# A pre-pass with its small tables made on GpSimd between loads, bf16 turning, and row factors from token rows

### What is the reference?

```python
def _rmsnorm(x, g):
    xf = x.astype(jnp.float32)
    y = xf * lax.rsqrt(jnp.mean(xf * xf, axis=-1, keepdims=True) + EPS)
    return (y * g.astype(jnp.float32)).astype(x.dtype)
...
    dt = jnp.exp(log_dt.astype(f32))[:, None]
    abar = jnp.exp(lam * dt)
    bbar = ((abar - 1.0) / lam)[..., None] * bmat
...
    hn = _rmsnorm(x, norm_mix_g)
    z = hn @ w_in
    b_a, c_a, h_a, u_b, gate_a, gate_b = jnp.split(z, SPLITS, axis=-1)
    conv_out, new_conv_buf = _causal_dwconv(c_a * h_a, conv_buf, conv_a_w)
    out_a = b_a * conv_out
    y_b, new_re, new_im = _ssm_mixer(u_b.reshape(bsz, t, SSM_G, SSM_H), ...)
    y_b = jax.nn.gelu(y_b.reshape(bsz, t, W_B)).astype(x.dtype)
    out_b = y_b * jax.nn.sigmoid(y_b @ glu_w + glu_b)
    merged = jax.nn.sigmoid(gate_a) * (out_a @ proj_a) + jax.nn.sigmoid(gate_b) * (out_b @ proj_b)
    x = x + merged @ w_out
    up = _rmsnorm(x, norm_ffn_g) @ w_up
    up, new_ffn_buf = _causal_dwconv(up, ffn_buf, ffn_conv_w)
    g, v = jnp.split(up + ffn_conv_b, 2, axis=-1)
    x = x + (jax.nn.silu(g) * v) @ w_down
```

### Which lines change?

GpSimd makes the powers, the factors G, the W3 tables and the turns RT in short parts, one part after the loads of each block, and half of the decay table's products; VectorE scales WU instead of ScalarE; ScalarE makes all decay sizes before the first turn. XK has four buffers and its first loads come earlier. The sums (contract, horner) of two blocks come one block after their states, which begin at block 7. The units turn EA by a bf16 identity from a bf16 copy EB, and the KT product is done as 32x32 pieces at the four column positions. Tile 0's factors come from six more token rows in XT (squared on ScalarE, spread over the partitions by a diagonal times ones), so its rows are read once, into buffers of their own. The first weight slab is loaded at block 41. The last contract comes after the first mixer block; in the mixer, one SSM output, one activation, the stores of y and the final additions are placed elsewhere.

```diff
-NXK = 3
+NXK = 4
 NXT = 2
+NST = 6
...
-    for b in range(4, NBL):
+    for b in range(7, NBL):
         STATES[b] = list(range(done, min(b, done + 2)))
...
+    SUMS = {b + 1: [q // 2 for q in STATES[b] if q % 2] for b in STATES}
+    UNIT0 = 11
...
+    STAT0 = 20
...
+    def stats_of(b):
+        out = [b + 1] if b + 1 < NBL else []
+        return out + [NBL + b - STAT0] if 0 <= b - STAT0 < NST else out
+    STATS = [0, 1, 2, 3, 4, 5, 6] + [q for b in range(6, NBL) for q in stats_of(b)]
+    XTPOS = {q: n for n, q in enumerate(STATS)}
...
+    SPREAD0 = 37
+    ROW0 = 40
+    ROWS = [(0, 0), (1, 0)] + [(0, ck) for ck in range(1, 8)] + [(1, ck) for ck in range(1, 8)]
     PPC = lambda n: (PP[:, n, :], PP[:, n + 1, :])
...
+        def store_turns(hf):
+            e.wait_ge(*at('turn', ('half', hf)))
+            for j in range(4):
+                e.dma_start(out=d_ssmr[4 * hf + j].rearrange("p (a r c) -> p a r c", a=2, r=4),
+                            in_=RT[:, :, 4 * j:4 * j + 4, :]).then_inc(*up('st_ssmr', 4 * hf + j, 16))
...
+        def rows_0(ks):
+            n = cols(0)
+            for k in ks:
+                if k >= 3:
+                    e.wait_ge(*at('hn', (0, k - 3)))
+                else:
+                    e.wait_ge(*at('tab', ('EA', 7, 1)))
...
-                if j == 1 and i:
-                    for q in range(4):
-                        store_y(i - 1, q)
+                if j >= 1 and j < 5 and i:
+                    store_y(i - 1, j - 1)
...
+        def powers():
+            e.wait_ge(*at('ld_lam', 0))
+            e.wait_ge(*at('dt', 0))
+            tt(x, lr, dt, MUL)
...
+            for k in range(1, 8):
+                cmul(G[k], pw[k], G[0], ('g', k))
+                if k % 3 == 1:
+                    yield
+            for ri in range(2):
+                follow()
...
+        def turns():
+            e.wait_ge(*at('recip', 'rho'))
+            for a in range(2):
...
+            for hf in range(2):
+                rows = slice(16 * hf, 16 * hf + 16)
+                if hf:
+                    e.wait_ge(*at('st_ssmr', 3))
+                follow()
+                link('pow', e.memset(RT[:, 0, :, 0:1], 1.0))
+                follow()
+                link('pow', e.memset(RT[:, 1, :, 0:1], 0.0))
...
+                for u in pwr:
+                    m = min(n, NCHMAX - n)
+                    bc = [a[:, rows].unsqueeze(2).to_broadcast([128, 16, m]) for a in u]
+                    v1, v2 = [a[:, 0:16 * m].rearrange("p (a c) -> p a c", c=m) for a in RV]
+                    i_r, i_i = RT[:, 0, :, 0:m], RT[:, 1, :, 0:m]
+                    tt(v1, i_r, bc[0], MUL)
+                    tt(v2, i_i, bc[1], MUL)
+                    tt(RT[:, 0, :, n:n + m], v1, v2, SUB)
+                    tt(v1, i_r, bc[1], MUL)
+                    tt(v2, i_i, bc[0], MUL)
+                    tt(RT[:, 1, :, n:n + m], v1, v2, ADD)
+                    n += m
+                    if n in (4, 16, 32, 64):
...
+        def decay_im(ck):
+            for b in range(2):
+                s = 2 * ck + b
+                o = TBL[:, b, 4 * ck:4 * ck + 4, :].rearrange("p q (g r c) -> p (q g) r c", g=2, r=2)
+                v = lambda a: a[:].rearrange("p (g c) -> p g c", c=64)
+                e.wait_ge(*at('tmg', s))
+                e.wait_ge(*at('tsin', s))
+                e.tensor_tensor(out=o[:, :, 1, :], in0=v(MG[s]), in1=v(FR[s % 4]), op=MUL).then_inc(*up('tim', s))
...
+        for b in range(3):
+            load_xk(b)
+        e.wait_ge(*at('lamg', 'th'))
+        e.wait_ge(*at('ld_cst', 0))
+        for a, ck in ROWS:
+            row(a, ck)
+        load_xt(0)
+        load_xt(1)
+        load_xk(3)
+        work = itertools.chain(powers(), out_of_states(), turns())
+        for ck in range(4):
+            decay_im(ck)
+            next(work, None)
+        nxt = 2
+        for b in range(NBL):
+            if b + NXK < NBL:
+                load_xk(b + NXK)
+            upto = len(STATS) if b + 3 >= NBL else XTPOS[b + 3] + 1
+            while nxt < upto:
+                load_xt(nxt)
+                nxt += 1
+            if b == ROW0 + 1:
+                for _ in work:
+                    pass
+                tables_done(e)
+                e.dma_start(out=WR[0][:, 0:FILL[0]], in_=d_wf[0][:, 0:FILL[0]]).then_inc(*up('w0', 0, 16))
+            if b < 4:
+                decay_im(4 + b)
+            next(work, None)
+        e.wait_ge(*at('hn', (0, 15)))
+        e.wait_ge(*at('ss', STATS[-1]))
         for i in range(NT):
             for q in range(NSLAB):
                 use = i * NSLAB + q
+                if use == 0:
...
-                    e.matmul(p[:, sl], ea[:, 0, sl], CA[:, 0, sc], start=True, stop=False)
-                    ins = e.matmul(p[:, sl], ea[:, 1, sl], CA[:, 1, sc], start=False, stop=True)
+                    for ri in range(2):
+                        for c in range(4):
+                            o = 128 * j + 32 * c
+                            ins = e.matmul(p[32 * c:32 * c + 32, 32 * j:32 * j + 32], EA[hf][:, ri, o:o + 32],
+                                           CA[:, ri, 512 * hf + o:512 * hf + o + 32], start=j == 0 and ri == 0,
+                                           stop=j == 3 and ri == 1, tile_position=(0, 32 * c), skip_group_check=True)
             else:
                 p = hold(3, [('w1copy', (k, hf, w))])
+                e.wait_ge(*at('eb', (k, hf)))
                 for j in range(4):
-                    ins = e.matmul(p[:, 128 * j:128 * j + 128], ea[:, 0 if w == 're' else 1, 128 * j:128 * j + 128],
-                                   cst[:, 128:256], start=True, stop=True)
+                    ins = e.matmul(p[:, 128 * j:128 * j + 128], EB[hf][:, 0 if w == 're' else 1, 128 * j:128 * j + 128],
+                                   IDB[:], start=True, stop=True)
             ins.then_inc(*up('ptab', (k, hf, w)))
...
-        def square_row(k, w):
-            h = cols(0) // 2
-            e.wait_ge(*at('sqn', (0, k)))
-            if k == 0:
-                hold(3, [('rs', (0, 'half', w))])
-            e.matmul(PS[:, 3, 0:h], ONES[:], HN[:, k, w * h:w * h + h], start=k == 0, stop=k == 15).then_inc(
-                *up('sqsum', (0, 'half', w, k)))
...
+        def spread_rows(w):
+            p = hold(3, [('rstd', (0, 'row', w))])
+            for q in (range(4) if w == 0 else range(4, NST)):
+                m = min(128, cols(0) - 128 * q)
+                e.wait_ge(*at('dg', q))
+                e.matmul(p[:, q % 4 * 128:q % 4 * 128 + m], ONF[:], DG[q % 4][:, 0:m], start=True, stop=True).then_inc(
+                    *up('sprow', q))
...
+            for ph in SUMS.get(b, []):
+                contract(ph)
...
-            while STATES.get(b) and 2 * phase + 1 < STATES[b][0] + (2 if b == NBL else 0):
-                contract(phase)
-                phase += 1
-            if b == NBL - 5:
-                for k in range(16):
-                    square_row(k, 0)
-            if b == NBL - 4:
-                for k in range(16):
-                    square_row(k, 1)
-        assert phase == NBL // 2
...
+                    if i == 0:
+                        for ph in SUMS[NBL + 1]:
+                            contract(ph)
...
             gate_a(1, 2)
             proj_a(1, 1)
+            ssm_out(i, 6, 0)
             ssm_out(i, 7, 3)
...
-        def scale_wu(kt):
-            e.wait_ge(*at('wuf%d' % (kt % 4), kt))
-            if kt == 0:
-                e.wait_ge(*at('ld_prm', 0))
-            act(WU[:, kt, :], WUF[kt % 4][:], AF.Identity, scale=prm[:, kt:kt + 1]).then_inc(*up('wu', kt))
...
+        def token_squares(q):
+            n = XTPOS[q]
+            e.wait_ge(*at('xt%d' % (n % NXT), q))
+            e.activation(out=XT[n % NXT][:], in_=XT[n % NXT][:], func=AF.Square, scale=D ** -0.5,
+                         accum_out=SS[:, q:q + 1]).then_inc(*up('ss', q))
...
+        def narrow(k, hf):
+            e.wait_ge(*at('tab', ('EA', k, hf)))
+            if k:
+                e.wait_ge(*at('ptab', (k - 1, hf, 'im')))
+            else:
+                e.wait_ge(*at('tbl', ('re', 15)))
+                e.wait_ge(*at('tim', 15))
+            act(EB[hf][:], EA[hf][:], AF.Copy).then_inc(*up('eb', (k, hf)))
...
+        def factor_row(w):
+            c0, c1 = (0, 512) if w == 0 else (512, cols(0))
+            e.wait_ge(*at('sprow', 3 if w == 0 else NST - 1))
+            if w == 0:
+                e.wait_ge(*at('pow', ('g', 7)))
+            act(RSTD[:, c0:c1], PS[:, 3, 0:c1 - c0], AF.Copy).then_inc(*up('rstd', (0, 'row', w)))
...
+        for ck in range(8):
+            decay_size(ck)
+        decay_turn(0)
+        decay_turn(1)
+        token_squares(0)
+        decay_turn(2)
+        token_squares(1)
+        decay_turn(3)
+        token_squares(2)
...
-            if b >= NBL - 11 and b < NBL - 5:
-                for k in range(3 * (b - NBL + 11), min(16, 3 * (b - NBL + 11) + 3)):
```

(191 more changed lines are left out.)

456 lines of the change are left out of this document (207 added, 249 removed).

### What did one profiled run look like?

How to read it: one execution, slowest core, us unless ns; L and a number is a source line. 1 busy time by engine, 2 the same in 40 slices (tenths; PEclk the granted TensorE clock), 3 DMA queues, 4 the chain that set the end, 5 groups by cost and what they waited for, 6 DMA issues and landing times.

```text
span 4266.8 us, 76724 instructions; the slowest of 8 cores (4250.0 to 4266.8 us)
## 1 busy us (share of the span) xinstructions
PE 4006.8 (94%) x30304; PEld 2549.0 (60%) x30304; DVE 1951.9 (46%) x4154; ACT 1028.6 (24%) x1373; POOL 324.6 (8%) x528
## 2 busy tenths in 40 slices
PE   4679996999999999998999999999988999999997
PEld 1345544666666666665666666666555666666664
DVE  5565524641146662145411466622564113777601
ACT  7334450111132221111111322211111113333200
POOL 4034310000000000000000000000000000000000
PEclk8789998999999999999999999999999999999998
DMA  4556796675655657886756555577756555555554
GB/s 124 107 124 133 134 183 155 157 171 108 119 111 108 113 105 149 163 188 160 171 108 120 111 107 113 105 151 168 191 122 167 113 105 104 106 112 110 105 104 108
DMA packets 112512, 556.04 MB, mean 130 GB/s; under 512 B 17376, under 2 KB 36256, under 8 KB 78368
## 3 DMA queue, kind: packets, MB, share of 16 engines
q0 software_dynamic: 47952, 415.26, 53.1%
q1 hardware_dynamic: 64208, 135.88, 9.7%
HBM read 935.20 MB, written 31.13 MB: 226 GB/s over the span
## 4 chain that ended last, share of the span: by engine, by line
PE 80%; DVE 9%; DMA 6%; issue 2%; ACT 2%; DVEq 0%; SPq 0%; ACTq 0%; POOL 0%; POOLq 0%
PE PS L758 71%; PE PS L614 5%; DMA XS<-xT 3%; DMA PK<-ssmw 1%; DVE PRD L1366 1%; PE PS L771 1%; PE PS L665 1%; DVE X L1617 1%; PE PS L806 1%; PE PS L631 1%; DMA WUF<-wu 1%; DVE EA L1178 1%; DVE QR L1434 0%; DVE T L1178 0%; PE PS L788 0%
## 5 line engine op out<-in xcount | busy, mean ns | idle before, releaser
L758 PE MATMUL PS<-HN,WR 128*128 128x352 bf16 (+1 forms) x14592 | 2226.8, 314 | 10.8 <-DVE YB L1560 9.2
L758 PEld LDWEIGHTS PS<-HN,WR 128*128 128x128 bf16 x14592 | 1426.3, 98 | 783.5 <-issue 15.3
L758 PE MATMUL PS<-ACTB,WR 128*128 128x352 bf16 (+1 forms) x4224 | 644.0, 314 | 3.1 <-DVE X L1646 3.1
L758 PEld LDWEIGHTS PS<-ACTB,WR 128*128 128x128 bf16 x4224 | 413.8, 98 | 225.9 <-issue 3.4
L892 ACT ACTIVATE TF<-RAW,prm_s 128x704 f32<-128x704 f32 (+1 forms) x352 | 283.2, 828 | 738.9 <-DVE STO L1687 563.7
L1646 DVE TENSOR_TENSOR X<-PS,X 128x704 f32<-128x704 f32 (+1 forms) x96 | 85.9, 896 | 678.4 <-PE PS L758 678.4
L593 POOL DMA_DIRECT2D WR<-wf x237 | 125.0, 528 | 3451.4 <-PE PS L758 3402.1
L614 PE MATMUL PS<-WU,XK 128*128 128x512 bf16 x1440 | 340.3, 392 | 29.9 <-DMA XK<-xk 25.4
L1696 DVE SCALAR_TENSOR_TENSOR TF<-RAW,prm_s,TF 128x704 f32<-128x704 f32 (+1 forms) x352 | 263.4, 769 | 18.6 <-DVE TF L1690 0.5
L1690 DVE SCALAR_TENSOR_TENSOR TF<-RAW,prm_s,TF 128x704 f32<-128x704 f32 (+1 forms) x352 | 268.4, 766 | 0.0
L614 PEld LDWEIGHTS PS<-WU,XK 128*128 128x128 bf16 x1440 | 141.6, 101 | 199.7 <-issue 57.6
(11 more groups left out here) (158 smaller groups left out, 2876.9 us busy)
## 6 DMA issues: line engine op xcount, KB each, us to landing
WR<-wf POOLq DMA_DIRECT2D x186, 1536.0 KB, 11.0
WR<-wf POOLq DMA_DIRECT2D x48, 1408.0 KB, 11.5
PK<-ssmw SPq DMA_DIRECT2D x24, 1280.0 KB, 8.0
XK<-xk POOLq DMA_DIRECT2D x48, 512.0 KB, 6.6
XT<-xt POOLq DMA_DIRECT2D x48, 512.0 KB, 7.1
XS<-xT SPq DMA_DIRECT2D x64, 352.0 KB, 9.9
XS<-xT SPq DMA_DIRECT2D x32, 360.0 KB, 10.0
X<-xT SPq DMA_DIRECT2D x8, 1408.0 KB, 36.8
```

What stands on the lines that cost most here:

```text
L758: ins = e.matmul(PS[:, 2 * p + b, 0:h], w[:, off + 128 * k:off + 128 * k + 128], rhs[:, k, b * h:b * h + h], start=k == 0, stop=k == nk - 1)
```

### What were the times without the change?

| | before |
|---|---|
| time, median of 3 | 4278.16 us (4277.2 to 4278.54) |
| profiled execution: time; span | 4268.33 us; 4266.8 us (cores 4250.0 to 4266.8 us) |
| busy PE, PEld, DVE, ACT, POOL | 4006.8, 2549.0, 1951.9, 1028.6, 324.6 us |
| DMA packets, moved bytes | 112512, 556.04 MB |
| mean granted TensorE clock per core | 0.972 to 0.974 |
| first mixer matmuls in the chain that ended last | 686.58 us |

### What did the forecast say?

It took the change to act on the pre-pass, where TensorE sets the end only where fed, with the start then bound by WU's loads; 60 + 35 + 25 + 12 = 132 us off 4278 gave 4146 us, range 4105 to 4195.

### What happened to the run time?

The edit hardly moved the run time (-0.48%).

| | before | after |
|---|---|---|
| time, median | 4277.68 us (4272.02 to 4278.54, 4 runs) | 4254.87 us (4253.34 to 4260.98, 4 runs) |
| ratio to before | 1 | 0.9952, 95% interval 0.9935 to 0.9969 |
| span of the slowest core, profiled | 4266.8 us (core 7) | 4252.5 us (core 0) |
| first mixer matmul, median over the cores | 682.4 us (674.6 to 688.5) | 685.5 us (680.3 to 690.1) |
| from there to the core's end, median over the cores | 3578.1 us | 3554.9 us |

A forecast was written before the change was run, and what follows sets the result against it.

The forecast's parts named there:

- GpSimd's longer list fits between loads, with four XK buffers as slack: Pre-pass: GpSimd's added work was expected to fit between the loads it issues; no us counted for it.
- The forecast's own way to a slower kernel: GpSimd's parts delay its loads 3 us in each of 45 blocks, other costs 20 us: near 4301 us; slower, chance 0.03.
- Early idle time: First 300 us of the pre-pass: of TensorE's 116.6 us idle, 55 stay and about 60 are saved.
- Late idle time: Pre-pass, 600 to 700 us: of TensorE's 37.9 us idle, 35 saved, as tile 0's rows are read once.
- The turning in bf16: Pre-pass: turning matmuls fall from 37.7 us in f32 to an estimated 12 in bf16, saving 25 us.
- The KT product: Pre-pass: four times as many, smaller matmuls, counted as even.
- The clock: Start of the pre-pass: clock rises sooner with fewer gaps; full speed would give 23 us, 12 counted.
- The mixer: After the pre-pass: the moves in the mixer were counted as even.

The follow-up runs named there:

- the first three edits: Changed kernel with the start reordered, the six further blocks of token rows left out and two late pre-pass waits moved: 4175.0 us, ratio 0.9778.

### Why was the prediction wrong, point by point?

The kernel got faster, as forecast, but for a reason that the forecast did not have: 4254.9 us measured, 4146 forecast with 4105 to 4195 as its range. Of 132 us, all in the pre-pass, none came; the pre-pass ended at 685.5 us (median over the cores) where it had ended at 682.4. The 23 us that came are from the mixer, which was counted as even, so the right direction was luck.

**The failed step: "GpSimd's longer list fits between loads, with four XK buffers as slack."** It looked at the block loads XK, which were indeed never late (0.7 us of waiting). The token rows XT go through the same GpSimd program and have two buffers. At the start their loads and the decay table make a ring: a load is issued, ScalarE has the squares of its rows ahead of the turn that GpSimd waits for next, then come GpSimd's products and a part of the powers, then the next load, 22 us a round. ScalarE waited 88.1 us for token rows in the first 200 us (28.2 us of it for a load behind the first parts of the powers, 44 us in three rounds of the ring), and TensorE 85.3 us for ScalarE. **This order of the token-row loads is the main cause of the missing gain**: with the powers first, the loads ahead of GpSimd's parts and the turn ahead of the squares, and nothing taken out, the changed kernel took 4192.3 us, 62.5 us less (60 by the ratios to the kernel before), and its pre-pass ended at 625.9 us.

The trace of the kernel before had a sign of it. The wait of 25.4 us for XK on core 7 was read as a late load; on cores 0 and 4 the same wait, before the same matmuls, is put down to ScalarE's PU (25.8 and 25.4 us). GpSimd had not issued block 3's load because it stood behind a load of token rows that waited for ScalarE's squares (GpSimd's timeline, kernel before, core 7):

```profile
103.64 0.60 POOL L580 DMA_DIRECT2D XT<-xt  x1 [21.90 <-ACT XT L936]
104.24 0.54 POOL L574 DMA_DIRECT2D XK<-xk  x1
```

A fourth XK buffer takes that wait off XK and leaves the one for the token factors. The forecast's own way to a slower kernel did name GpSimd's parts as a delay of its loads, but at an even 3 us in each block and with a chance of 0.03; what came was concentrated in the start, at 22 us a round.

**Early idle time: 60 us of 116.6 were to be saved.** None was: the changed kernel idled 137.6 us in its first 300 us. The weight loads were taken as the bound of the start, and the chain behind the scaling of blocks 3 to 5 (the token factors) wasn't followed. The term was too large besides: with the loads reordered 87.2 us of idle time were left there, where the forecast left about 55, among it a wait of 17.0 us for a decay column.

**Late idle time: 35 of 37.9 us.** From 600 to 700 us idle time did fall, to 14.5 us, but from 500 to 600 us it rose from 4.7 to 18.8 us, and TensorE waited 25.8 us for PU after 480 us, 12.8 and 12.5 of it in single pieces. Moving the first weight slab behind the last token rows, and GpSimd's wait for the turns' store two blocks on, took those waits from 25.8 to 5.6 us, but brought 13.0 us for PRD, and the time fell by 7 us (3 by the ratios), which is no gain shown. The chain of work at that end then has waits of 18.1 and 13.6 us for loads of tile 0's rows.

**A cost that the sum did not have: the six further blocks of token rows.** They put two loads of XT into one block, through two buffers. Left out, with their squares, the kernel took 4233.4 us, 21.5 us less (20 by the ratios).

**Another: GpSimd beside VectorE.** The VectorE product of two SBUF operands, 128x512 in f32, took 799 ns on average before and 1043 ns after; GpSimd's own product took 1967 and 1972 ns. With the start and the late waits reordered and the further rows left out, leaving out four of six GpSimd operations of each W3 table brought 17.6 us more (4175.0 to 4157.4 us). The Trainium skill, page "GPSIMD Engine Reference", section "Specifications", says that GpSimd shares its SBUF interfaces with VectorE, with contention for VectorE instructions that have two SBUF inputs. The trace agrees in the main: of VectorE's groups with two SBUF inputs this product, the 128x512 differences (858 to 1133 ns) and the 128x128 sums of KT (485 to 1727 ns) grew, though the 128x512 sums that make EA fell (1201 to 927 ns), and the product with an input in PSUM (PRD, 1217 and 1218 ns) did not change.

**The turning in bf16: 25 us of TensorE's work.** Right as a size of the work: 37.7 us became 13.8. **The KT product: even.** Wrong on the good side: 50.2 us became 12.3, with 32-column pieces at four column positions. That is 62 us less work than before, yet 62 us less of busy time is no gain while TensorE waits for its inputs.

**The clock: 12 us back.** It did not come: the granted clock from 100 to 200 us was 0.69 (0.74 before), as TensorE had more gaps there. With the token-row loads reordered it was 0.91 in that stretch, with TensorE busy 77.1 us of 100 instead of 41.5, so the link between gaps and clock was right, and the gaps were not.

**The mixer: even.** It gained 23 us. With its reordering alone put on the kernel before, the ratio was 0.9934 (0.9912 to 0.9955), as good as the whole change's 0.9952; the wait for the SSM weights fell from 12.1 to 2.1 us, and 7.9 us for OUTA went.

**The account.** The pre-pass was to end 132 us earlier, and ended 3 us later. With the token-row loads of the start reordered, the further rows left out and the late waits moved, together, it ended at 604.1 us; with GpSimd's operations left out too, at 582.9 us, 99.5 us before the 682.4 us of the kernel before. In time these were 74 and 93 us by the ratios, of the 109 us between forecast and result; two of these edits leave out work that the kernel needs. Some 32 us of the forecast stay missing in the pre-pass and were not traced to a cause. With the first three edits VectorE still stood 39.5 us for the rows of tile 0 at its end, and TensorE 17.0 us for a decay column in its start.

### What carries over to other kernels?

When computation moves onto an engine that issues loads, list every load behind it with its buffers, not only the largest, and follow each to the next issue: a load that is issued after a wait for an engine which itself waits for that load's data makes a ring, and its round is the pace. A cut in the work of the busiest engine is worth little in a stage where that engine has begun to wait. Small reorderings in every tile deserve a line in the sum: here they were the whole gain of 23 us, 18 of it in two waits that all but went.

### What was not expected of the hardware?

VectorE paid nearly all of the price for running beside GpSimd. Its 128x128 operation with two SBUF inputs (KTst) took 485 ns on average before, 1727 ns after, and 925 ns with fewer GpSimd operations, while GpSimd's 128x1024 product stayed at 1967 and 1972 ns, and its difference W3st grew by 4%, from 2363 to 2458 ns. The mean hides how it comes: the 128x512 product took 692 ns at the median in both kernels, and single ones up to 2430 ns before and 2790 ns after; of the eight KTst operations the median went from 352 to 2016 ns, about the length of one GpSimd product.

And the KT product's f32 matmuls of 32x32 outputs at four column positions (1024 records, of 198 ns each) kept TensorE busy only 12.3 us, where those of 128x128 (256 records, of 278 ns each) took 50.2 us, though both stream 32,768 columns. The Trainium skill, page "TensorEngine Tiling (Array Packing)", section "Tiling Modes", says that different tiles can load weights and multiply in parallel; the trace agrees, busy time having fallen to a quarter. The durations alone would not show it, as they overlap at one position too: 256 x 278 ns are 71 us in 50.2 us of busy time.
